# Pass A of a hybrid decoder layer: value columns projected last, with the scans, squares, roots and gating re-ordered around them

## What was changed

Pass A takes the groups in the order f, q, g, v (the weights are loaded in that order too). ScalarE evicts g in its own slots 8 to 11; the decay work (Ln, scan, Exp, qT and kT), which began in slot 8, begins in slot 12 and its last quarter falls into slots 0 and 1 of the next iteration, where VectorE also evicts the fourth v. Scores move to slots 2 to 5, kv to 4 to 7, outputs to 8 to 11, the mean squares to 12 and 14 and to slots 0 and 1 of the following iteration, with the roots placed between the exponentials. The output is multiplied by gain and gate (`gate`) before its root is known, and by the root afterwards (`norm`), so its PSUM bank no longer waits for the root. The mean squares and roots have four buffers, and the gate a second one, in the half of hT that pass B fills later. The sample tokens' pieces move to other slots. Pass B keeps its order.

```diff
-GROUPS = {"A": "fqvg", "B": "vkqg"}
+GROUPS = {"A": "fqgv", "B": "vkqg"}
...
-    out += [(("w", "A", grp, kk), "pool") for grp in "qvg" for kk in range(4)]
+    out += [(("w", "A", grp, kk), "pool") for grp in "qgv" for kk in range(4)]
...
+SAMPLE_AT = {"A": ((1, 8), (1, 10), (2, 0), (2, 6), (2, 8), (2, 10), (3, 0), (3, 7)),
+             "B": tuple((it, u) for it in (5, 6) for u in (5, 8, 11, 14))}
...
+    if 2 <= it <= 4 and u < 2:
+        out.append(("ms", j - 1, u + 2))
     if j >= 0:
-        if u < 4:
-            out += [("kv", j, u), ("sc", j, u)]
-        if it in (1, 5) and u == 3:
+        if (it, u) in ((1, 6), (5, 3)):
             out.append(("ssc", pass_of(it)))
-        if it in (1, 5) and u == 4:
+        if (it, u) in ((1, 7), (5, 4)):
             out.append(("sintra", pass_of(it)))
-        if it == 7 and u == 4:
-            out.append(("smu", "B"))
-        if it in (3, 7) and u == 6:
-            out.append(("sms", pass_of(it)))
         if pass_of(j) == "A":
-            at = {5: ("o", j, 0), 6: ("o", j, 1), 7: ("ms", j, 0), 8: ("ms", j, 1), 10: ("o", j, 2), 11: ("o", j, 3),
-                  12: ("ms", j, 2), 13: ("ms", j, 3)}
-            out += [at[u]] if u in at else []
+
+            if 4 <= u < 8:
+                out.append(("kv", j, u - 4))
+            if 2 <= u < 6:
+                out.append(("sc", j, u - 2))
+            if 8 <= u < 12:
+                out.append(("o", j, u - 8))
+            if (it, u) == (3, 11):
+                out.append(("sms", "A"))
+            if it < 4 and u in (12, 14):
+                out.append(("ms", j, u // 2 - 6))
+            if it == 4 and 11 <= u < 15:
+                out.append(("ms", j, u - 11))
...
+        p = pass_of(it)
+        for i, at in enumerate(SAMPLE_AT[p]):
+            if (it, u) == at:
+                out += [("inter", p, i), ("skv", p, i, 0)]
+            if (it, u) == (at[0], at[1] + 1):
+                out.append(("skv", p, i, 1))
...
+        hB = hT[:].rearrange("p a b -> p (a b)")[:, 4 * NTOK:8 * NTOK]
+        SGS = [SG, hB[:, 0:4096].bitcast(F32).rearrange("p (h t) -> p h t", h=4)]
+        ob += [hB[:, 4096 + i * 1024:5120 + i * 1024].bitcast(F32) for i in range(2)]
+        rs += [hB[:, 6144 + i * 1024:7168 + i * 1024].bitcast(F32) for i in range(2)]
...
+        def ob_of(w):
+            return ob[MSN[w] % depth(w)]
+
+        def rs_of(w):
+            return rs[MSN[w] % depth(w)]
+
+        def depth(w):
+
+            return 4 if (w[1] if w[0] == "sms" else pass_of(w[1])) == "A" else 2
+
+        def sg_of(j):
+            return SGS[j % 2] if j < 4 else SG
...
-                    if j:
-                        e.wait_ge(s["mix"], MSN["ms", j - 1, idx] + 1)
-                    dst = SG[:, idx, :]
+                    back = 2 if j <= 4 else 1
+                    if j >= back:
+                        e.wait_ge(s["mix"], MSN["ms", j - back, idx] + 1)
+                    dst = sg_of(j)[:, idx, :]
...
             def root(w):
 
                 n = MSN[w]
                 p = w[1] if w[0] == "sms" else pass_of(w[1])
                 e.wait_ge(s["pe_ms"], n + 1)
-                if n >= 2:
-                    e.wait_ge(s["mix"], n - 1)
-                e.activation(out=rs[n % 2][:], in_=ps[7][:], func=AF.Ln, bias=epsc if p == "A" else 0.0).then_inc(s["rln"], 1)
+                if n >= depth(w):
+                    e.wait_ge(s["mix"], n - depth(w) + 1)
+                r = rs_of(w)
+                e.activation(out=r[:], in_=ps[7][:], func=AF.Ln, bias=epsc if p == "A" else 0.0).then_inc(s["rln"], 1)
                 e.wait_ge(s["rln"], n + 1)
-                e.activation(out=rs[n % 2][:], in_=rs[n % 2][:], func=AF.Exp, scale=-0.5).then_inc(s["rs"], 1)
+                e.activation(out=r[:], in_=r[:], func=AF.Exp, scale=-0.5).then_inc(s["rs"], 1)
...
+                    if 1 <= it < 5 and u == 0:
+                        exps(j, 3)
+                        if j:
+                            root(("ms", j - 1, 2))
+                        else:
+                            ln_s()
+                    if 1 <= it < 5 and u == 1:
+                        turn_keys(j, 1)
+                        if j:
+                            root(("ms", j - 1, 3))
+                        else:
+                            exps_s()
+                            turn_sample("A")
...
+                        if u < 12:
+                            (tanh_f, silu_q, silu_g)[u // 4](it, u % 4)
+                        if it == 0 and u in (3, 7, 11):
+                            (tanh_f, silu_q, silu_g)[u // 4](0, "s")
+                    if (it, u) == (3, 10):
+                        square(("sms", "A"))
+                    if (it, u) == (7, 5):
+                        square(("sms", "B"))
+                    if 0 <= j < 4 and 8 <= u < 12:
+                        square(("ms", j, u - 8))
...
-                        if u == 8:
+                        if u == 12:
                             ln_f(it, 0)
                             ln_f(it, 1)
-                        if u == 9:
+                            if it == 3:
+                                root(("sms", "A"))
+                        if u == 13:
+                            if j >= 0:
+                                root(("ms", j, 0))
                             exps(it, 0)
+                        if u == 14:
+                            exps(it, 1)
                             ln_f(it, 2)
-                        if u == 10:
-                            exps(it, 1)
+                        if u == 15:
+                            if j >= 0:
+                                root(("ms", j, 1))
                             ln_f(it, 3)
-                        if u == 11:
                             exps(it, 2)
-                        if u == 12:
-                            exps(it, 3)
-                            if it == 0:
-                                ln_s()
-                        if u == 13:
                             turn_keys(it, 0)
-                            if it == 0:
-                                exps_s()
-                        if u == 15:
-                            turn_keys(it, 1)
-                            if it == 0:
-                                turn_sample("A")
-                    elif it < 8:
+                    if it == 4 and u in (12, 13):
+                        root(("ms", j, u - 12))
+                    if it == 4 and u == 14:
+                        root(("ms", 3, 2))
+                        root(("ms", 3, 3))
...
-                if it < 8:
+                if 4 <= it < 8:
                     for idx in range(4):
                         silu_g(it, idx)
-                    if it in SAMPLE_IT:
...
+            def gate(j, h):
+
+                e.wait_ge(s["sq"], MSN["ms", j, h] + 1)
+                e.wait_ge(s["ea"], EV[j, "g", h][1])
+                e.scalar_tensor_tensor(out=sg_of(j)[:, h, :], in0=o_bank(("o", j, h))[:], scalar=tc("ag")[:, h:h + 1], in1=sg_of(j)[:, h, :],
+                                       op0=ALU.mult, op1=ALU.mult).then_inc(s["nrm"], 1)
+
             def norm(w):
 
                 n = MSN[w]
                 _, j, h = w
-                bank = o_bank(("o", j, h))
-                gn = tc("ag" if j < 4 else "bg")
+                r = rs_of(w)
+                t0 = (j % 4) * 512
                 e.wait_ge(s["rs"], n + 1)
-                e.scalar_tensor_tensor(out=rs[n % 2][:], in0=bank[:], scalar=gn[:, h:h + 1], in1=rs[n % 2][:],
-                                       op0=ALU.mult, op1=ALU.mult).then_inc(s["nrm"], 1)
-                e.wait_ge(s["nrm"], ON["o", j, h] + 1)
-                e.wait_ge(s["ea"], EV[j, "g", h][1])
-                t0 = (j % 4) * 512
                 if j < 4:
-                    e.tensor_tensor(out=hT[:, h, t0:t0 + 512], in0=rs[n % 2][:], in1=SG[:, h, :], op=ALU.mult).then_inc(s["mix"], 1)
+                    e.wait_ge(s["nrm"], ON["o", j, h] + 1)
+                    e.tensor_tensor(out=hT[:, h, t0:t0 + 512], in0=sg_of(j)[:, h, :], in1=r[:], op=ALU.mult).then_inc(s["mix"], 1)
...
-                    if it < 4 and 8 <= u < 12:
-                        v_evict(it, u - 8)
-                        if it == 0 and u == 11:
+
+                    if 1 <= it < 5 and u == 0:
+                        v_evict(j, 3)
+                        if it == 1:
                             v_evict(0, "s")
+                        qk(j, 3)
+                        if j:
+                            norm(("ms", j - 1, 1))
+                    if 1 <= it < 5 and u == 1:
+                        if j:
+                            norm(("ms", j - 1, 2))
+                        else:
+                            scan_s()
+                            qk_s()
+                    if 2 <= it < 5 and u == 2:
+                        norm(("ms", j - 1, 3))
...
+                    if 0 <= j < 4 and 9 <= u < 13:
+                        gate(j, u - 9)
```

(113 more changed lines are left out.)

8 lines of the change are left out of this document (2 added, 6 removed).

## The computation

```python
proj = (x @ w_in).astype(f32)                      # 8 groups of 512 columns
qa, fa, ia, ga, qb, kb, vb, gb = jnp.split(proj, cuts, axis=-1)
f = lb + (1.0 - lb) * jax.nn.sigmoid(fa)
# gated recurrence: S_t = diag(f_t) S_(t-1) + k_t v_t^T, o_t = S_t^T q_t (chunkwise)
o_a, s_a_new = gated_recurrence(heads_a(silu(qa)), heads_a(1.0 - f), heads_a(ia), heads_a(log(f)), s_a)
o_a = o_a * rsqrt(mean(square(o_a), -1, keepdims=True) + NORM_EPS) * a_norm_g
o_a = o_a * silu(ga)
# pass B: retention with rope on qb, kb, a layer norm of o_b, then silu(gb)
mix = concatenate([o_a, o_b], -1) @ w_out
h = layer_norm(DN_ALPHA * x + mix, ...)            # then SwiGLU, layer norm, gated embeddings
```

## The kernel as it stood

| what | value |
|---|---|
| time, median of 3 runs (range) | 1261.55 us (1258.4 to 1263.69) |
| the profiled execution: its time / its span on the slowest core (2) | 1268.07 us / 1266.5 us |
| spans of the 8 cores in it | 1249.5 to 1266.5 us |
| busy of the span: TensorE, VectorE, ScalarE, GpSimd | 1003.1, 713.3, 341.6, 316.7 us |
| first slot of iterations 1, 2, 3, 4 starts at about | 78, 141.5, 204.3, 268 us |
| TensorE's first feed-forward matmul starts at | 524.9 us |

### One profiled run, no edit

One profiled execution on the slowest core, in us unless ns is written; L12 is line 12 of the kernel. 1 busy time (PEld: TensorE's weight loads), 2 busy tenths in 40 slices (PEclk: granted clock), 3 DMA queues, 4 the chain that ended last, 5 costly groups with the idle time before them and its releaser, 6 DMA issues.

```text
span 1266.5 us, 17389 instructions; the slowest of 8 cores (1249.5 to 1266.5 us)
## 1 busy us (share of the span) xinstructions
PE 1003.1 (79%) x5087; PEld 486.4 (38%) x5186; DVE 713.3 (56%) x1260; ACT 341.6 (27%) x584; POOL 316.7 (25%) x267
## 2 busy tenths in 40 slices
PE   3766767688888874427799899989999998998774
PEld 1333333334444431113344544534454453434431
DVE  0546666467587662264688334454443344777863
ACT  1424343536546563011111111101111111222221
POOL 5605443101133000532223410113003000333332
PEclk9978888888999997678899999999999998999987
DMA  9603536112133102795455830244104000233321
GB/s 289 216 13 133 151 133 175 47 45 69 43 125 84 51 18 60 238 216 142 125 133 148 191 111 1 69 132 164 36 1 154 1 10 9 80 84 90 92 81 50
DMA packets 94587, 126.95 MB, mean 100 GB/s; under 512 B 57632, under 2 KB 63136, under 8 KB 94496
## 3 DMA queue, kind: packets, MB, share of 16 engines
q1 hardware_dynamic: 40608, 112.45, 28.0%
q10 hardware_dynamic: 53888, 13.38, 6.7%
HBM read 94.61 MB, written 17.83 MB: 89 GB/s over the span
## 4 chain that ended last, share of the span: by engine, by line
PE 37%; DVE 8%; DMA 7%; issue 4%; POOL 3%; ACT 2%; ACTq 1%; DVEq 0%; SPq 0%; POOLq 0%
PE psb L1368 11%; PE psb L1374 11%; PE psb L1388 10%; DMA hT<-hb 3%; PE psb L1407 2%; PE psb L1350 2%; DVE R L1566 2%; DVE st L1528 2%; DVE R L1544 2%; POOL rs L1628 2%; DMA stage<-w_out 2%; DMA h2T<-hb 1%; ACT hb L1458 1%; DMA xsl<-xp 1%; DMA stage<-wu 1%
## 5 line engine op out<-in xcount | busy, mean ns | idle before, releaser
L1368 PE MATMUL psb<-hT,wgs 128*128 128x512 bf16 (+2 forms) x861 | 181.8, 351 | 40.5 <-issue 26.8
L1388 PE MATMUL psb<-wds,actb 128*128 128x512 bf16 x728 | 178.3, 381 | 7.5 <-DVE R L1566 6.4
L1555 DVE TENSOR_TENSOR actb<-sgt,psb 128x512 bf16<-128x512 f32 (+2 forms) x110 | 66.7, 607 | 203.9 <-PE psb L1374 192.7
L1374 PE MATMUL psb<-hT,wus 128*128 128x512 bf16 (+2 forms) x870 | 179.1, 348 | 0.5
L1474 ACT ACTIVATE sgt<-psb 128x512 f32<-128x512 f32 (+2 forms) x110 | 58.7, 533 | 392.4 <-PE psb L1368 383.0
L1566 DVE TENSOR_TENSOR R<-psb,R 128x512 f32<-128x512 f32 x204 | 137.1, 688 | 35.4 <-PE psb L1388 27.4
L484 PE MATMUL psb<-xTb,wA 128*128 128x512 bf16 x371 | 104.9, 433 | 49.1 <-ACT SG L671 24.5
L1368 PEld LDWEIGHTS psb<-hT,wgs 128*128 128x128 bf16 x880 | 86.2, 99 | 124.6 <-issue 45.2
L1374 PEld LDWEIGHTS psb<-hT,wus 128*128 128x128 bf16 x880 | 86.5, 98 | 76.5 <-issue 1.3
L1388 PEld LDWEIGHTS psb<-wds,actb 128*128 128x128 bf16 x748 | 72.3, 98 | 93.6 <-issue 15.9
L1407 PE MATMUL psb<-w,h2T 128*128 128x512 bf16 x265 | 71.0, 410 | 42.2 <-DMA h2T<-hb 41.4
(11 more groups left out here) (156 smaller groups left out, 1299.9 us busy)
## 6 DMA issues: line engine op xcount, KB each, us to landing
stage<-wl SPq DMA_DIRECT2D x22, 512.0 KB, 5.7
stage<-wd SPq DMA_DIRECT2D x22, 512.0 KB, 5.0
stage<-wg SPq DMA_DIRECT2D x20, 512.0 KB, 4.4
stage<-wu SPq DMA_DIRECT2D x20, 512.0 KB, 5.5
xsl<-xp SPq DMA_DIRECT2D x16, 512.0 KB, 4.4
yp<-R SPq DMA_DIRECT2D x16, 512.0 KB, 2.9
stage<-xT SPq DMA_DIRECT2D x12, 512.0 KB, 6.9
wB<-wl SPq DMA_DIRECT2D x10, 512.0 KB, 8.5
```

Source lines behind the costliest of these rows:

```text
L1368: r = e.matmul(ps[B_G][:, 0:n], lhsT=wgs[G % 2][:, k, hs(c)], rhs=hT[:, k, t0:t0 + n], start=(k == 0), stop=(k == 7))
L1374: r = e.matmul(ps[bank][:, 0:n], lhsT=wus[G % 2][:, k, hs(c)], rhs=hT[:, k, t0:t0 + n], start=(k == 0), stop=(k == 7))
L1388: r = e.matmul(ps[B_D[q]][:], lhsT=actb[(G * NB + b) % 2][:, c, hs(t - BTILES[b][0])], rhs=wds[G % 2][:, c, half(q)], start=(c == 0), stop ...
L1555: e.tensor_tensor(out=actb[(G * NB + b) % 2][:, c, 0:n], in0=sgt[m % 2][:, 0:n], in1=ps[u_bank(G, m)][:, 0:n], op=ALU.mult).then_inc(s["ac ...
```

## Timing with the edit

Faster: a run takes 1.4% less time than it did.

The changed kernel takes 1242.65 us (median of 4 runs, 1239.06 to 1245.09) where the kernel before, run beside it, takes 1259.97 us: the ratio is 0.9857, with a 95% interval of 0.9821 to 0.9894, so the gain is 17.3 us. The profiled execution took 1239.06 us with a span of 1237.5 us on its slowest core.

What follows compares the result with a forecast made beforehand. Waits between engines, not any one engine, were taken to bound the kernel. Gains of 53 us less 12 and 6 us gave 35 us, 2 us of it lost in iteration 4: 1228 us, range 1208 to 1252 us.

Steps and rivals of the forecast that it cites:

- the loss in iteration 4: Iteration 4 takes over the end of block 3, VectorE becomes busier: nothing to minus a few us, 2 us in the sum.
- Gone waits for g and for squares: Between 60 and 300 us, TensorE's waits of 24.5 us for g's eviction and 14.6 us for squares should go: 39 us.
- Half of the wait for masked scores: Scores and chunk states no longer share four slots, so about half of TensorE's 10.5 us wait goes: 5 us.
- Clock: Fewer stops raise TensorE's clock from about 0.85 to 0.92, about 3 us in each of three iterations: 9 us.
- New wait at each boundary: Tanh of the next block stands behind the last exponentials, these behind scans: 3 us at four boundaries, 12 us lost.
- Sample pieces too close: Two sample pieces in slots 8 and 10 are closer than a state's store and load: 6 us more on TensorE.
- The prediction's own rival: Decay chain is the limit; split, it stops tanh 15 us per boundary, iteration 4 grows: about 1270 us; slower, chance 0.06.

## Afterwards

### Why the prediction was right in its range and half wrong in its size

The forecast was 1228 us (1208 to 1252) from 1261.55 us, a gain of 33 us; measured were 1242.65 us and a gain of 17.3 us. Direction and range held. One term, the loss in iteration 4, was mis-sized by 12.4 us, and that is most of the 15.7 us between the two gains; the errors of the other terms nearly cancel.

**The main cause of the gain.** TensorE no longer stands behind ScalarE's decay chain in pass A. Pass A therefore ends 33.9 us earlier: pass B starts at 228.5 instead of 262.4 us. Of TensorE's time up to there 22.5 us are idle time that is gone (88.2 to 65.7 us) and 10.0 us busy time (173.6 to 163.6 us). Evicting g in its own slots alone, by a plain copy in the kernel before, gave 17.3 of these 33.9 us; placing two squares ahead of the exponentials as well gave 3.7 us more. Both partial kernels leave out the silu of g in pass A, so a part of what they gained may be that. The remaining 13 us came only with the whole reordering, which starts the decay chain behind the evictions, lets its end run into the next iteration and moves the products that need the keys to later slots; these parts were not separated further. On the cores read, TensorE waited 6.4 and 4.2 us for transposed keys in the two partial kernels, and in the second one 19.6 us for roots; in the changed kernel no wait for transposed keys is left and the roots cost 15.1 us between 60 and 262 us.

**What gave half of it back.** Iteration 4, in which pass B begins, grew from 53.0 to 67.4 us in the median of eight cores, so that only 20.3 us of the 33.9 us are left when iteration 5 starts (295.5 against 315.8 us) and 22.4 us when the feed-forward matmuls do (501.5 against 523.9 us). The timed 17.3 us, with 13 to 23 us as their interval, agree with that; the two profiled executions differ by 29 us, so single executions scatter by more than what is left to explain. The partial kernel with the copy of g and the two squares shows the same from the other side: it ends pass A 12.9 us later than the changed kernel, keeps iteration 4 at 52.7 us and comes out level, at 0.9875 of the time before (0.9791 to 0.9958) against 0.9857.

**Terms of the sum, one by one.**

- Gone waits for g and for squares, 39 us: right in the trace, since neither is left in the stretch. As a price they were not additive: each wait that a partial kernel freed became in part another.
- Half of the wait for masked scores, 5 us: wrong. It is 10.0 us after the change, 10.5 us before.
- Clock, 9 us: about right for pass A. Without the mean squares, of which two moved into iteration 4, TensorE's busy time up to pass B fell by 7.0 us (160.1 to 153.1 us), at a granted clock that rose from 0.81 to 0.93 in iteration 1 and from 0.86 to 0.93 in iteration 3, hardly in iteration 2 (0.88 to 0.89). The sum had no term for the clock of iteration 4, which fell from 1.00 to 0.89 in the median of the cores.
- New wait at each boundary, for tanh behind the last exponentials, 3 us each, 12 us in all: the size was near, the wait was another. For tanh TensorE waits 1.1 us. The wait for the root of a mean square grew from 6.3 to 15.1 us, and 4.9 us are new for evictions of v.
- Sample pieces too close, 6 us more: wrong as a difference. Waits of sample pieces for GpSimd were there before, 12.5 us, and are 8.3 us after. The place itself was rightly named: with one piece moved three slots earlier iteration 2 took 56.4 instead of 63.1 us and the kernel 0.9793 of the time before (0.9756 to 0.9831).
- Up to the start of pass B the sum came out right: 39 + 5 + 9 - 12 - 6 = 35 us forecast, 33.9 us measured, in part by errors that cancel. That is luck in part: the terms for scores and samples were each off by about 5 us or more, in opposite directions.
- Iteration 4, "nothing to minus a few us", with 2 us in the sum: the step that failed. It measured 14.4 us.

**Why iteration 4 grew.** The prediction saw that VectorE takes over the end of block 3 there, and it does: 49.2 us busy instead of 39.2. It took this for nearly free because it weighed only VectorE's busy time against the length of an iteration. Of the 14.4 us, 6.9 us are idle time of TensorE (9.8 to 16.7 us) and 7.5 us its busy time (43.2 to 50.7 us). Of the busy time about 3 us are two mean squares carried over from block 2, and 4.9 us the same products as before at the lower clock (40.1 to 45.1 us without the mean squares); in this stretch TensorE waits 3.18 us for a root and runs its next eight matmuls in 3.62 instead of 1.89 us.

Two edits tried the causes, read on cores 4 to 7. With 6 us of VectorE's work left out (the sine products of that block), iteration 4 took 66.7 us instead of 68.1 us, which is within the spread of the cores. With the state's key-value products moved two slots up, out of the slots in which the rotated keys free their banks, it took 63.7 us, and the key slots 14.2 instead of 19.4 us (10.5 us before the change). What locked the key slots is read in the trace: VectorE waits 1.82 us for a product that stands on TensorE behind another, which itself waits 2.19 us for VectorE. Yet TensorE's idle time in iteration 4 fell by about 1 us in either edit (17.1 to 16.3 and 16.1 us); the move gave its other 3.4 us as busy time, at a clock of 0.96 instead of 0.89, and the timed kernel did not get faster by it (0.9889 of before against 0.9857; the spans of cores 4 to 7 fell from 1233.6 to 1223.4 us in the median, but other cores, at a lower granted clock, set the time). So the waits are not explained by the place of one chain alone. A term for moved work should have asked what the moved work now stands in front of, and on which two engines.

The prediction's own rival, given 1270 us, named a growing iteration 4, but put it beside a stop of tanh of 15 us at each boundary. The growth came, the stop did not (1.1 us).

The Trainium skill, on its page Perfetto Trace Analysis, section Identifying the Most-Contended Engine, would have the engine with the highest occupancy optimised first. Iteration 4 does not bear it out: VectorE was busy 49.2 of 67.4 us, next to TensorE's 50.7 us, and 6 us off it shortened the iteration by 1.4 us. The same page's section Optimization Strategy, to find the gaps on the engine and what blocks them, fits what the rows show here: the waits of 2.19 and 3.34 us in the key slots led to the edit that shortened these slots by 5.2 us.

**Left open.** The v slots of iteration 4, 13.0 us before and 17.6 us after, and the last 3.7 us of its key slots were not traced to a cause by a run. In the trace the v slots hold the wait of 3.18 us for a root and the slow products behind it.

### What to carry to other kernels

When an engine's queue is reordered so that work crosses an iteration's border, price the last border separately: there the carried work meets another stage, whose own hand-overs it can lock into a ring, and whose clock it can cost; here that took back 14 of 34 us. A wait that the trace names is no price for its removal. 24.5 us of waits for g were worth 17 us, and 15 us of waits for squares less than 4 us, because the chain behind them was next in line; but a sample piece's wait of 3.9 us was worth 6.7 us, in part because the products behind it ran at full clock again. When an edit shortens a stage, split what it gave into idle time and busy time of TensorE: moving four small groups of products gave 4.4 us, of which 1.0 us was idle time and 3.4 us came with the clock.

### What the runs showed of the hardware that was not expected

Some of VectorE's operations on SBUF took two to three times as long beside a cast of GpSimd. VectorE's timeline in iteration 2 of the kernel after (the same two operations twice each):

```profile
117.16 1.59 DVE L1023 SCALAR_TENSOR_TENSOR qT<-SQ,ca,EB 128x512 bf16<-128x512 f32 x1
...
121.58 0.74 DVE L1023 SCALAR_TENSOR_TENSOR qT<-SQ,ca,EB 128x512 bf16<-128x512 f32 x1
...
134.63 2.56 DVE L949 TENSOR_SCALAR Sbf<-Z,elast 128x128 bf16<-128x128 f32 x4 [0.18 <-DVE Z L942]
...
139.00 0.87 DVE L949 TENSOR_SCALAR Sbf<-Z,elast 128x128 bf16<-128x128 f32 x4 [0.18 <-DVE Z L942]
```

GpSimd's timeline at the two long ones:

```profile
114.62 2.60 POOL L229 CAST xTb<-stage 128x1024 bf16<-128x1024 f32 x2 [0.75 <-DMA stage<-xT]
117.17 1.03 POOL L1236 CAST wB<-wB 128x1024 bf16<-128x1024 f32 x1
...
134.63 1.04 POOL L229 CAST xTb<-stage 128x1024 bf16<-128x1024 f32 x1 [5.93 <-DMA stage<-xT]
135.88 1.04 POOL L229 CAST xTb<-stage 128x1024 bf16<-128x1024 f32 x1 [0.21 <-DMA stage<-xT]
```

The product takes 1.59 instead of 0.74 us where one cast ends and the next, of 1.03 us, begins with it, and the four state products take 2.56 instead of 0.87 us beside two casts. Over all eight cores the product (L1023) took 1.54 to 1.59 us in 17 of its 128 runs: those in which a cast of GpSimd began with it, from 0.08 us before to 0.02 us after its start. In the other 111 it took 0.74 to 0.76 us, also where a cast began later within it.

The Trainium skill states on its page SBUF — State Buffer, section Who interferes with whom, that VectorE and GpSimd share a port pair, that a VectorE operation with two SBUF inputs contends with a GpSimd operation that reads SBUF, and that one in a two-port mode contends with GpSimd. The trace agrees for the product beside casts, whose two inputs lie in SBUF (1.59 against 0.74 us). It shows too that an overlap alone need not cost anything: beside the masking of values (L1242, TENSOR_SCALAR), which reads SBUF as well, the product kept 0.74 us, also in the eight cases in which one such operation covered its whole length, while a scan beside that masking took 1.64 instead of 1.22 us in the kernel before. In which mode the state products run no row here shows. So the order on GpSimd can change VectorE's times too, which no sum of mean durations shows.
